# The odd units of a weight stream issued by GpSimd, the even ones by SyncE, in a hybrid conv and SSD block on eight cores

## The chip, the cores and the metric
One Trainium2 chip, all eight cores, no exchange between them: each core computes 32 of the 256 positions and reads the whole weight set for itself. The metric is the device time of the slowest core in microseconds.

## The reference
One layer over 256 positions of width 2048, all float32. x is normalised (RMSNorm) and multiplied by one projection `w_in`, whose columns feed two groups. The first is a gated linear unit, a causal depthwise convolution of 31 taps, LayerNorm and swish. The second is a Mamba-2 SSD group: causal convolution of 4 taps, SiLU, per-head decay, chunked scan, gate z, grouped RMSNorm. Then
```
mix = concat([u, y]) @ w_out          x = x + rmsnorm(mix)
h   = rmsnorm(x)
f   = (silu(h @ w_gate) * (h @ w_up)) @ w_down        x = x + rmsnorm(f)
```
with 5632 hidden columns in the feed-forward part. The inputs are about 200 MB of weights for each core, read once.

## The kernel before
The weights pass through `ring`, a tile of 8 slots (`SLOTS`) of 128 partitions x 4096 floats: a slot holds 2048 KB. The list `stream` (L238 to L248) holds 101 units in the order in which TensorE wants them, numbered from 0: 20 of the input projection (`MIX_ORDER`: column blocks, glu, c, z), 8 of `w_out` (n = 20 to 27), 48 of `w_ffn` (n = 28 to 75, the last 16 of 1536 KB), 20 of `w_down` (n = 76 to 95), 3 of 1024 KB (`w_last`, n = 96 to 98) and 2 of 512 KB (`w_end`, n = 99 and 100).

SyncE's program (L279 to L289) issues, on its own queue, the two halves of x, the small dt weights and then the units in order. Unit n goes to slot n % 8. From n = 8 on SyncE first waits until `multiplied` is at least n - 7, that is until TensorE has used unit n - 8, whose slot it takes. Each slot has its own semaphore `unit_loaded`, on which TensorE waits before it uses a unit. So at most 8 units are issued and not used up, all in one queue.

TensorE's program is the other side of this: for each unit it waits for the landing, multiplies, and counts `multiplied` up. Its order around the stream is written out by hand: transposes of x, 20 units of the projection with the convolutions and the scan's products among them (L833 to L861), 8 units of `w_out` (L899), the norm with a wait for VectorE and ScalarE, three passes of the feed-forward (L933), then `w_down` (L953) in the same order as the list, with the last row of weights cut in two halves so that ScalarE and VectorE can work on one while the other comes. VectorE and ScalarE do norms, convolutions and gates.

GpSimd's program (L295 to L331) only makes constants: memsets, masks, then a copy of the dt weights that waits for their transfer (L327), and the product `skip` (L331), its last instruction. It issues no transfer. ScalarE's queue has three small loads at the start and half of the output at the end.

Of the kernel before, what the change touches and what calls it, by code (L numbers as in the profile page):

```python
# [30 lines left out]
WH = WIN // P  # L31
# [24 lines left out]
SLOTS = 8  # L56
# [38 lines left out]
def build(nc, x_win, x_own, params, post, w_dt, w_glu, w_c, w_blocks, w_z, w_out, w_ffn, w_down, w_last, w_end, out):  # L95
    ctx = ExitStack()
    with ctx:
# [12 lines left out]
        def keep(name, shape):  # L110
            return sb(name, shape)[0]

        def sem(name):
            return ctx.enter_context(nc.semaphore(name))

        ring = keep("ring", [P, SLOTS, UNIT])
# [74 lines left out]
        unit_loaded = [sem(f"unit_loaded{i}") for i in range(SLOTS)]  # L191
        multiplied = sem("multiplied")
        x_loaded = [sem(f"x_loaded{i}") for i in range(WH)]
# [36 lines left out]
        def pcol(name, i, n=1):  # L230
            return par[:, PAT[name] + i:PAT[name] + i + n]

        def over(ap, n):

            return ap.unsqueeze(2).to_broadcast([P, ap.shape[1], n])


        stream = [({"glu": w_glu, "c": w_c, "block": w_blocks, "z": w_z}[kind][n], UNIT) for kind, n in MIX_ORDER]  # L238
# [3 lines left out]
        for w, (_, width), k in zip(w_ffn, PASSES, PASS_K):  # L242
            AT_FFN.append(len(stream))
            stream += [(w[n], k * 2 * TILES * width) for n in range(KC // k)]
# [33 lines left out]
        @block.sync  # L278
        def _(sp):  # L279
            for h in range(WH):  # L280
                sp.dma_start(x_rows[:, h, :], x_win[h * P:(h + 1) * P, :]).then_inc(x_loaded[h], 16)
            sp.dma_start(dt_cols[:, :, :], w_dt).then_inc(dtw_loaded, 16)
            for n, (src, size) in enumerate(stream):
                if n >= SLOTS:
                    sp.wait_ge(multiplied, n - SLOTS + 1)
                sp.dma_start(ring[:, n % SLOTS, 0:size], src).then_inc(unit_loaded[n % SLOTS], 16)
            sp.wait_ge(out_made, 1)
            sp.dma_start(out[:, 0:RW // 2], h_row[:, 0:RW // 2]).then_inc(stored, 16)
            sp.wait_ge(stored, 16 * 2)  # L289
# [4 lines left out]
        @block.gpsimd  # L294
        def _(pool):  # L295
            pool.memset(eps, EPS).then_inc(eps_set, 1)
            for table, value in ((ident, 0.0), (later, 1.0), (same_token, 0.0), (seen, 1.0), (delta, 0.0), (of_tile, 0.0)):
                pool.memset(table[:], value).then_inc(blank, 1)
            pool.memset(dt_w[:, :, :], 0.0).then_inc(dtw_blank, 1)
            pool.memset(ones[:, :], 1.0).then_inc(consts, 1)  # L300
            pool.memset(mean_w[:, :], 1.0 / DC).then_inc(consts, 1)
            pool.memset(x_pad[:, :, 0:TAPS4 - 1], 0.0).then_inc(consts, 1)
            pool.wait_ge(blank, 6)
            pool.affine_select(out=ident[:, :], in_=ident[:, :], compare_op=ALU.not_equal, fill=1.0, base=0,
                               pattern=[[-1, P]], channel_multiplier=1).then_inc(consts, 1)

            pool.affine_select(out=later[:, :], in_=later[:, :], compare_op=ALU.is_gt, fill=0.0, base=0,
                               pattern=[[-1, P]], channel_multiplier=1).then_inc(consts, 1)

            pool.affine_select(out=seen[:, :], in_=seen[:, :], compare_op=ALU.is_ge, fill=0.0, base=P - OWN,  # L310
                               pattern=[[1, OWN]], channel_multiplier=-1).then_inc(consts, 1)

            pool.affine_select(out=delta[:, :], in_=delta[:, :], compare_op=ALU.not_equal, fill=1.0, base=OWN - P,
                               pattern=[[-1, OWN]], channel_multiplier=1).then_inc(consts, 1)

            pool.affine_select(out=of_tile[:, :, :], in_=of_tile[:, :, :], compare_op=ALU.not_equal, fill=1.0, base=0,
                               pattern=[[-1, TILES], [0, OWN]], channel_multiplier=1).then_inc(consts, 1)

            for j in range(TILES):
                if j:  # L320
                    pool.wait_ge(consts, CONSTS - TILES + j)
                pool.affine_select(out=same_token[:, :, :], in_=same_token[:, :, :], compare_op=ALU.not_equal, fill=1.0,
                                   base=-j * OWN, pattern=[[0, TILES], [-1, OWN]], channel_multiplier=1).then_inc(consts, 1)

            pool.wait_ge(dtw_blank, 1)
            pool.wait_ge(dtw_loaded, 16)
            pool.tensor_copy(dt_w[:, :, 0:HEADS], dt_cols[:, :, :]).then_inc(dtw_padded, 1)  # L327

            pool.wait_ge(consts, CONSTS)
            pool.wait_ge(par_loaded, 16)  # L330
            pool.tensor_tensor(skip[:, :, :], over(pcol("d_skip", 0, HEADS), OWN),  # L331
                               delta[:, :].unsqueeze(1).to_broadcast([P, HEADS, OWN]), ALU.mult).then_inc(skip_made, 1)

        @block.scalar
        def _(act):
# [107 lines left out]
            def row_squares(n, part, rows):  # L443

                sums, _, _ = row_stat(n)
                width = rows.shape[1]
                act.activation(sq_work[:, part * width:(part + 1) * width], rows, ACT.Square,  # L447
                               accum_out=sums[:, part:part + 1]).then_inc(sums_squared, 1)

            def row_root(n):  # L450
                _, rms, _ = row_stat(n)
                act.wait_ge(sums_joined, n + 1)
                act.activation(rms, ps[:, STAT_BANKS[n], n:n + 1], ACT.Sqrt, bias=eps, scale=1.0 / D).then_inc(rms_made, 1)
# [593 lines left out]
```

## Time and profile before
| | us |
|---|---|
| median of 3 runs | 608.82 |
| lowest and highest run | 605.8, 620.16 |
| span of the profiled execution, slowest core (core 1) | 611.2 |
| spans of all cores in it | 601.2 to 611.2 |
| TensorE busy | 385.5 (63%) |
| chain that ended last: transfers | 69% |

The profiled execution is known by its span alone, 611.2 us from the first to the last instruction; its own device time, with what lies around the span, is not given beside it. The three timed runs are other executions. The page of the profile has six parts: busy time of each engine; the span in 40 slices with the granted TensorE clock and the bytes moved; the queues; the chain that ended last; the costliest groups; and the transfers from issue to landing.

### The profile page before, as it was taken

How to read it: one execution, taken by the hardware profiler on the slowest of the kernel's cores; microseconds unless marked ns; L12 is line 12 of the kernel's file. 1: busy time of each engine (PE TensorE's matmuls, PEld its weight loads, DVE VectorE, ACT ScalarE, POOL GpSimd, SP SyncE). 2: the span in 40 equal slices, each digit the busy share in tenths (PEclk: the TensorE clock that was granted, in tenths of full speed). 3: DMA queues.
4: the chain of work that ended last, by engine and by line, in shares of the span. 5: the costliest groups of instructions: out<-in, count | busy, mean ns of one | idle time of the engine just before them, and what ended most of it. 6: DMA issues, size and time to landing. Idle time of an engine off the chain costs nothing.

```text
span 611.2 us, 5545 instructions; the slowest of 8 cores (601.2 to 611.2 us)
## 1 busy us (share of the span) xinstructions
PE 385.5 (63%) x2541; PEld 171.0 (28%) x2541; DVE 63.5 (10%) x117; ACT 54.3 (9%) x107; POOL 5.5 (1%) x26
## 2 busy tenths in 40 slices
PE   2899999999954655546346364654544564545555
PEld 2758667687611101000011010111101221212222
DVE  1241111574301000000000000000000000000001
ACT  4232112211401100000000000000000100000000
POOL 3000000000000000000000000000000000000000
PEclk9999999999986657567776766576777557566658
DMA  8999999999999999999999999999999999999981
GB/s 263 336 338 335 333 341 340 332 340 338 339 339 342 321 341 342 339 345 336 344 337 342 336 341 338 341 335 335 343 343 342 340 342 333 342 336 342 337 287 47
DMA packets 15583, 200.49 MB, mean 328 GB/s; under 512 B 1732, under 2 KB 2244, under 8 KB 2632
## 3 DMA queue, kind: packets, MB, share of 16 engines
q1 hardware_dynamic: 15120, 199.50, 96.5%
q10 hardware_dynamic: 440, 0.64, 0.3%
q8 instruction: 20, 0.33, 0.2%
q14 instruction: 3, 0.02, 0.0%
HBM read 199.87 MB, written 0.26 MB: 327 GB/s over the span
## 4 chain that ended last, share of the span: by engine, by line
DMA 69%; PE 29%; ACT 1%; DVE 1%; issue 0%; DVEq 0%; SPq 0%
DMA ring<-in_w_ffn 36%; DMA ring<-in_w_down 22%; PE ps L766 14%; DMA ring<-in_w_out 5%; PE ps L744 5%; DMA ring<-in_w_end 4%; PE ps L942 3%; PE ps L884 2%; DMA x_rows<-in_x_win 2%; PE ps L821 1%; PE ps L754 1%; PE ps L789 1%; ACT x_t L356 0%; ACT xs_t L345 0%; PE ps L721 0%
## 5 line engine op out<-in xcount | busy, mean ns | idle before, releaser
L942 PE MATMUL ps<-ring,h_t 128*32 128x512 f32 (+1 forms) x768 | 140.2, 873 | 128.4 <-DMA ring<-in_w_ffn 127.6
L884 PE MATMUL ps<-ring,hid_t 128*32 128x256 f32 x704 | 71.8, 575 | 61.7 <-DMA ring<-in_w_down 59.0
L942 PEld LDWEIGHTS ps<-ring,h_t 128*32 128x32 f32 x768 | 26.3, 143 | 239.3 <-DMA ring<-in_w_ffn 188.4
L766 PE MATMUL ps<-x_t,ring 128*128 128x256 f32 x384 | 84.7, 380 | 0.0
L766 PEld LDWEIGHTS ps<-x_t,ring 128*128 128x128 f32 x384 | 72.4, 190 | 12.0 <-issue 2.5
L884 PEld LDWEIGHTS ps<-ring,hid_t 128*32 128x32 f32 x704 | 29.6, 153 | 104.2 <-DMA ring<-in_w_down 56.4
L681 DVE TENSOR_TENSOR hidden<-ps,silu_gate 128x512 f32<-128x512 f32 (+1 forms) x3 | 1.9, 646 | 268.7 <-PE ps L942 268.7
L744 PE MATMUL ps<-ring,x_t 128*64 128x512 f32 x128 | 28.3, 595 | 0.0
L475 ACT ACTIVATE silu_gate<-ps 128x512 f32<-128x512 f32 (+1 forms) x3 | 1.7, 562 | 243.7 <-PE ps L942 243.7
L884 PE MATMUL ps<-ring,y_t 128*32 128x512 f32 x64 | 11.8, 878 | 12.5 <-DMA ring<-in_w_out 12.5
L572 DVE SCALAR_TENSOR_TENSOR xs_t<-x_pad,par,xs_t 128x256 f32<-128x256 f32 x24 | 11.6, 484 | 47.7 <-ACT x_pad L378 47.2
L688 DVE TENSOR_TENSOR scaled<-ps,post_g 128x256 f32<-128x256 f32 x2 | 0.8, 424 | 133.8 <-ACT sq_work L447 133.8
L447 ACT ACTIVATE sq_work<-ps 128x256 f32<-128x256 f32 (+1 forms) x3 | 1.4, 456 | 150.6 <-PE ps L884 150.6
L744 PEld LDWEIGHTS ps<-ring,x_t 128*64 128x64 f32 x128 | 8.8, 137 | 17.7 <-issue 17.7
L712 PE MATMUL ps<-ident,x_rows 128*128 128x128 f32 x32 | 5.6, 350 | 12.7 <-DVE x_rows L493 12.7
L545 DVE TENSOR_TENSOR taps_prod<-u_near,par 128x992 f32<-128x992 f32 x8 | 9.5, 1190 | 3.5 <-ACT u_near L406 3.3
L549 DVE TENSOR_REDUCE u<-taps_prod 128x32 f32<-128x992 f32 x8 | 9.5, 1186 | 0.3
L376 ACT ACTIVATE xs_t<-ps,par 128x256 f32<-128x256 f32 x8 | 4.5, 566 | 46.7 <-PE ps L766 46.7
L712 PEld LDWEIGHTS ps<-ident,x_rows 128*128 128x128 f32 x32 | 5.0, 184 | 13.0 <-issue 11.0
L884 PEld LDWEIGHTS ps<-ring,y_t 128*32 128x32 f32 x64 | 2.2, 138 | 20.7 <-DMA ring<-in_w_out 13.4
L821 PE MATMUL ps<-ring,x_t 128*32 128x256 f32 x128 | 7.5, 381 | 0.0
L884 PE MATMUL ps<-ring,u 128*32 128x512 f32 x64 | 7.5, 595 | 0.0
(149 smaller groups left out, 145.6 us busy)
## 6 DMA issues: line engine op xcount, KB each, us to landing
ring<-in_w_ffn SPq DMA_DIRECT2D x32, 2048.0 KB, 47.2
ring<-in_w_down SPq DMA_DIRECT2D x20, 2048.0 KB, 47.5
ring<-in_w_ffn SPq DMA_DIRECT2D x16, 1536.0 KB, 35.5
ring<-in_w_glu SPq DMA_DIRECT2D x8, 2048.0 KB, 38.1
ring<-in_w_out SPq DMA_DIRECT2D x8, 2048.0 KB, 34.9
ring<-in_w_blocks SPq DMA_DIRECT2D x6, 2048.0 KB, 34.0
ring<-in_w_z SPq DMA_DIRECT2D x4, 2048.0 KB, 29.8
ring<-in_w_c SPq DMA_DIRECT2D x2, 2048.0 KB, 34.2
```

What stands on the lines that cost most here:

```text
L376: act.activation(dst, src, ACT.Identity, bias=pcol("xb", i), scale=pcol("xw", i * TAPS4 + TAPS4 - 1)).then_inc(x_first, 1)
L545: dve.tensor_tensor(taps_prod[:, :, :], windows(u_near[:, b, at:at + 1], [1, OWN], [1, TAPS]), pcol("dw_w", b * TAPS, TAPS).unsqueeze(1).t ...
L549: dve.tensor_reduce(u[:, b, :], taps_prod[:, :, :], AXIS_X, ALU.add).then_inc(conv_done, 1)
L572: dve.scalar_tensor_tensor(dst, x_pad[:, m % 2, k:k + WIN], pcol("xw", i * TAPS4 + k), dst, ALU.mult, ALU.add).then_inc(x_tap, 1)
L712: last = pe.transpose(ps[:, q, i * P:(i + 1) * P], x_rows[:, h, (k0 + i) * P:(k0 + i + 1) * P], ident[:, :])
L744: last = pe.matmul(near_tile(NB * g + b, j), x_t[:, k, WIN - NEAR:WIN], w[:, i, g, b, j, :], start=(k == 0), stop=(k == KC - 1))
L754: last = pe.matmul(near_tile(C_BANK, j)[:, 0:CW], x_t[:, k, WIN - NEAR:WIN], w[:, i, j, :], start=(k == 0), stop=(k == KC - 1))
L766: last = pe.matmul(ps[:, block_bank(m), 0:WIN], w[:, b, k, :], x_t[:, k, :], start=(k == 0), stop=(k == KC - 1))
L789: last = pe.matmul(ps[:, LN_BANK, at:at + OWN], mean_w[:, :], src[:, b, :], start=(b == 0), stop=(b == CB - 1))
L821: last = pe.matmul(tile(Z_BANK, j)[:, 0:GPT * GW], x_t[:, k, WIN - OWN:WIN], w[:, i, j * GPT * GW:(j + 1) * GPT * GW], start=(k == 0), sto ...
L884: last = pe.matmul(tile(bank, j)[:, 0:width], chunk, w[:, i, j, b, :], start=(first and i == 0), stop=(final and i == len(chunks) - 1))
L942: last = pe.matmul(tile(pass_banks(i)[g], j)[:, 0:width], h_t[:, k, :], w[:, q, g, j, :], start=(k == 0), stop=(k == KC - 1))
```

## The change
SyncE skips the units of odd number. GpSimd issues them on its own queue, behind its constants and behind a wait for the second half of x, with the same condition on `multiplied`. Slots, semaphores, sizes, order of use and every other engine's program stay.
```diff
             for n, (src, size) in enumerate(stream):
+                if n % 2:
+                    continue
                 if n >= SLOTS:
                     sp.wait_ge(multiplied, n - SLOTS + 1)
                 sp.dma_start(ring[:, n % SLOTS, 0:size], src).then_inc(unit_loaded[n % SLOTS], 16)
@@
                                delta[:, :].unsqueeze(1).to_broadcast([P, HEADS, OWN]), ALU.mult).then_inc(skip_made, 1)
+            pool.wait_ge(x_loaded[WH - 1], 16)
+            for n in range(1, len(stream), 2):
+                src, size = stream[n]
+                if n > SLOTS:
+                    pool.wait_ge(multiplied, n - SLOTS + 1)
+                pool.dma_start(ring[:, n % SLOTS, 0:size], src).then_inc(unit_loaded[n % SLOTS], 16)
```

## Rows read from the trace of the kernel before

**Rows 1.** The fastest core: span and mean granted TensorE clock.
```profile
core 5: 601.2 us, clock 0.760
```
**Rows 2.** The page: head, engines' busy time, bytes in 40 slices, bytes in all.
```profile
span 611.2 us, 5545 instructions; the slowest of 8 cores (601.2 to 611.2 us)
PE 385.5 (63%) x2541; PEld 171.0 (28%) x2541; DVE 63.5 (10%) x117; ACT 54.3 (9%) x107; POOL 5.5 (1%) x26
...
GB/s 263 336 338 335 333 341 340 332 340 338 339 339 342 321 341 342 339 345 336 344 337 342 336 341 338 341 335 335 343 343 342 340 342 333 342 336 342 337 287 47
...
q1 hardware_dynamic: 15120, 199.50, 96.5%
```
**Rows 3.** The page: chain that ended last, share of the span by engine and by line.
```profile
DMA ring<-in_w_ffn 36%; DMA ring<-in_w_down 22%; PE ps L766 14%; DMA ring<-in_w_out 5%; PE ps L744 5%; DMA ring<-in_w_end 4%; PE ps L942 3%; PE ps L884 2%; DMA x_rows<-in_x_win 2%; PE ps L821 1%; PE ps L754 1%; PE ps L789 1%; ACT x_t L356 0
```
**Rows 4.** Stretches of core 1: length, busy us, granted clock, DMA share, GB/s.
```profile
0.00:132.70 132.70, 118.98 (x604) 83.21 (x608) 38.99 (x73) 33.40 (x65) 5.48 (x26) 1.00 0.99 328
7.00:14.30 7.30, 3.27 (x16) 3.28 (x16) 1.45 (x2) 4.20 (x5) 1.40 (x2) 1.00 0.99 308
14.30:21.20 6.90, 4.21 (x51) 2.86 (x49) 4.44 (x7) 3.60 (x15) 0.01 (x1) 1.00 1.01 323
21.20:35.70 14.50, 14.50 (x73) 12.57 (x69) 4.84 (x21) 3.86 (x7) 0.00 (x0) 1.00 1.01 345
202.10:437.00 234.90, 126.39 (x656) 24.16 (x660) 1.38 (x2) 2.39 (x4) 0.00 (x0) 0.64 1.00 339
437.00:575.00 138.00, 69.79 (x639) 25.27 (x631) 0.56 (x1) 2.47 (x4) 0.00 (x0) 0.67 1.00 340
591.00:596.00 5.00, 2.98 (x32) 1.34 (x28) 0.00 (x0) 0.00 (x0) 0.00 (x0) 0.50 0.53 208
596.00:605.70 9.70, 6.97 (x90) 3.24 (x85) 0.06 (x1) 0.48 (x2) 0.00 (x0) 0.84 0.11 46
```
**Rows 5.** Who waited for whom: total us, times, longest.
```profile
PE ps L942 <- DMA ring<-in_w_ffn: 127.6, 46, 5.2
PE ps L884 <- DMA ring<-in_w_down: 59.0, 20, 4.7
```
**Rows 6.** The waits of SyncE's queue.
```profile
SPq L286 <- PE ps L942: 260.5, 48, 10.4
SPq L286 <- PE ps L884: 135.1, 25, 8.0
```
**Rows 7.** Line 286 from 200 to 575 us: ns of one issue, min/median/max; then landing.
```profile
L286 SPq DMA_DIRECT2D ring<-in_w_ffn x40: 327/328/328, 205.8 to 434.7; - x40
...
DMA to landing us min/median/max: 30.6/46.4/48.9
```
**Rows 8.** Issues: count, KB each, median us to landing; first unit and parameters.
```profile
ring<-in_w_blocks SPq DMA_DIRECT2D x1, 2048.0 KB, 18.2
par<-in_params ACTq DMA_DIRECT2D x1, 221.0 KB, 7.6
```
**Rows 9.** Timeline: start us, us, engine, line; at the start.
```profile
2.18 0.64 SPq L286 DMA_DIRECT2D ring<-in_w_blocks  x1
7.04 1.91 ACT L345 ACTIVATE xs_t<-x_rows 128x2048 f32<-128x2048 f32 x1 [3.28 <-DMA x_rows<-in_x_win]
13.26 1.05 POOL L331 TENSOR_TENSOR skip<-par,delta 128x512 f32<-128x512 f32 x1
21.20 7.17 PE L766 MATMUL ps<-x_t,ring 128*128 128x256 f32 x32
```
**Rows 10.** Ends of the chains: start us, us; core 1, then core 5.
```profile
581.20 24.35 DMA ring<-in_w_end
605.69 0.67 PE ps L884 x8
...
555.94 36.72 DMA ring<-in_w_last
592.79 3.64 PE ps L884 x32
```

## The prediction
> **What bounds the kernel now.** I read the page's head and its 40 slices first. TensorE is busy for 63% of 611.2 us, the other engines for 10% and less, but the bytes flow at one level, 321 to 345 GB/s, from the third slice to the 38th [rows 2]. The chain that ended last is made of ring transfers for `w_ffn`, `w_down` and `w_out` [rows 3]. Two stages show. Up to about 160 us TensorE works without a break (the chain has the lines of the projection there) and the transfers run at full share beside it. From 202 to 575 us TensorE is busy for a little over half of each stretch, at a granted clock of 0.64 to 0.67 (between the levels of 1.2 and 2.4 GHz), while the transfers hold a share of 1.00 at 339 to 340 GB/s [rows 4]; it waits 127.6 us for `w_ffn` and 59.0 us for `w_down` [rows 5]. A slower clock costs nothing here.
>
> SyncE is no bound: one issue takes 0.33 us and a landing comes 46.4 us later [rows 7], which is 7 to 8 units of 6.2 us (2.10 MB by 340 GB/s). It spends its time waiting for TensorE to free a slot [rows 6]. The queue is thus filled as far as the slots allow, and was so before the change. The 199.5 MB of its queue [rows 2] by 340 GB/s make 586.8 us of the span of 611.2.
>
> The last part of the span is different. From 591 to 596 us only 208 GB/s flow and from 596 to 605.7 us only 46 [rows 4]: most of the transfer is over and a few late rows are awaited. Those 1.49 MB would take 4.4 us at 340 GB/s and take 14.7, so **unevenness costs 10.3 us** on core 1. Core 5 has a span of 601.2 us, 10.0 less [rows 1]; its last chain leaves the transfers at 592.7 us, core 1's at 605.6 [rows 10].
>
> **The change, part by part.** *50 issues leave SyncE, 51 stay.* 50 x 0.33 us = 16 us of a queue that waits for TensorE for hundreds: worth nothing.
>
> *50 issues and 47 waits for a slot join GpSimd's queue, behind its constants.* Its last instruction, at 13.26 for 1.05 us [rows 9], ends at 14.3 us; the new wait for x is over by then (ScalarE squares the second half at 12.4 us). Nothing else of GpSimd comes behind the waits, so none of its work is held up; it is idle for the rest. No row has a transfer issued by GpSimd. Its issue could cost from 0.33 us (SyncE's) to whatever; it decides only above 12.3 us, the time in which one odd unit and one even one pass at 340 GB/s. I take a few us at most, hidden below three other units in flight.
>
> A rule that speaks against the change: the Trainium skill, "SBUF — State Buffer", on the shared port of VectorE and GpSimd, says that descriptors of a GpSimd transfer can't be written while VectorE runs certain two-port operations. If it bit for all of VectorE's 63.5 us [rows 2], the sum would still not move: 39.0 of them lie before 132.7 us, in many short operations, and from 202 to 437 us VectorE is busy for 1.4 us [rows 4].
>
> *The start.* Unit 0 is issued at 2.18 us and lands 18.2 us later, at 20.4 [rows 8, 9]; TensorE takes it at 21.20 [rows 9]. From about 14.5 us unit 1 now shares the engines with it. The first slice moves 263 GB/s over 15.3 us [rows 2], 4.0 MB: x and its companions with 2.7 (their sizes in the kernel) and 1.3 of unit 0's 2.1. With an even share the missing 0.8 MB take 5 us instead of 2.5, and the slowest rows, which now need 5.9 us more, up to 11.8. I take a landing 3 us later, so TensorE starts 2 us late (ends: 0 and 5). That eats a reserve and not the end: 328 GB/s over 132.7 us [rows 4] are 43.5 MB, less 2.7 of x and small loads 19.4 units landed, while 14 are used and 22 issued. So 2.6 units, 16 us of transfer, are still queued at the tightest place, and being 5 us late leaves 11.
>
> *The middle.* Two queues share the engines. How, the start lets one guess: the parameters (221 KB, ScalarE's queue) take 7.6 us to land, beside the first half of x (1024 KB, SyncE's queue), which ScalarE starts to square at 7.04 us [rows 8, 9]. Both have 128 rows, one is 4.6 times smaller, and they end together: turns go by the row. Ring rows are equal in both queues, so units n and n+1 should now land together, in pairs every 12.3 us, the even one 6 us later than before. TensorE is busy for 126.4 of 234.9 us in the first feed-forward stretch [rows 4], so 3.3 us for a unit of 6.2; a pair is done 6.6 us after landing; slots come free 6.2 and 3.3 us later than now, on average 4.8 us or 0.8 unit of some 7 in flight. The engines never run dry. Cost 0. *Were the share uneven*, the odd units would arrive late, SyncE's queue would be stopped by the slots after at most four units, and the other would have the engines: the bytes in total are the same, and so is the end.
>
> *The rate with two queues* is the unknown with the largest price, as no row has two queues with large rows. I take 340 GB/s (no change), as the engines already have share 1.00. The nearest rows on both sides are 345 GB/s (21.2 to 35.7 us) and 323 (14.3 to 21.2) [rows 4]: over 199.5 MB -8.5 us and +30.8 us.
>
> *The end.* The even list has 1 MB more in its last part (n = 96, 98, 100 against 97, 99), so either queue may finish last. If the odd ones do, TensorE has 97, 98, 99 and 100 together behind the last landings instead of 0.67 us of work [rows 10]: up to 1.3 us more. I take +0.7 (ends 0 and 1.3).
>
> **Sum:** 0 + 0 + 0 + 0.7 on a span of 611.2, so 611.9. The profiled execution's own device time isn't shown; the median of the runs, 608.8, lies 2.4 below its span. The same 0.1% on the median gives 609.5 us.
>
> **Rivals.** *A, slower: the late rows get later.* The end waits for the slowest of the transfer engines, 10.3 us on core 1. Descriptors that GpSimd writes must be fetched by the engines from somewhere; if that loads some engines more than others, their lag over 590 us grows from 1.7% of it. It decides (over 2%, 12.2 us) once the lag more than doubles; tripled it gives +20.6, 629 us. For it: the end already hangs on the slowest engine. Against it: one descriptor for a 16 KB row is little. The Trainium skill, "DMA: Bandwidth & Descriptors", section "Latency and other measured facts", says that two of the 16 engines are usually slower and guesses contention by GpSimd's descriptor rings as the cause; here the lag is there though GpSimd issues nothing, so the rows show at least another cause. Chance 0.12.
>
> *B, slower: the rate falls* to the 323 GB/s of the short stretch: +30.8, 640 us. For it: the 308 GB/s from 7 to 14.3 us, where two queues are active; against it: those are small rows, and 323 stands where only one queue works. 0.04. *C: GpSimd's issue takes more than 12.3 us a unit*: at 13 us, 50 x 13 = 650. 0.02.
>
> *D, faster: with two queues the engines even out.* Core 1 ends like core 5: -10.0, 599 us, still within 2%; only with 345 GB/s beside it, -18.5, 590. 0.07 for the first, 0.04 for the second.
>
> *E: the split doesn't show*, as one queue is served ahead of the other: units land in another order, the time stays at 609. 0.11, beside 0.60 for the forecast.
>
> **The numbers.** 2% of 608.8 is 12.2 us (596.6 to 621.0), about what a measurement of this kernel can tell from no change. Within it lie the forecast, E and the first of D: 0.78. Faster by over 2%: 0.04. Slower: A, B and C, 0.18. The range takes in most of D's first case and A up to a lag more than doubled: 601 to 625.
>
> **What would show it.** Right: a GpSimd queue with about half of the 199.5 MB; 335 to 342 GB/s in the middle slices; TensorE's waits for `w_ffn` half as many and twice as long; GpSimd's and SyncE's queues waiting for TensorE. The median landing time stays near 46 us. A shows as more slices below 300 GB/s at the end, B as a lower level in all slices, C as gaps in the DMA share with GpSimd's queue not waiting for TensorE. The forecast falls if the transfer share leaves 1.00 between 20 and 575 us, or the level moves by more than 7 GB/s.

## The result and the profile after

The changed kernel takes 608.37 us (median of 20 runs, 607.05 to 618.36); the kernel before, in 20 runs beside it, 606.15 us. The ratio is **1.004, 95% interval 1.0022 to 1.0058**: about 2.4 us slower (1.3 to 3.5), clear of noise and far inside 2%. A few executions, in which the cores of one die run some per cent longer, are left out of all ratios. The forecast was 609.5 us with +0.1%. In each of these 20 runs the device time lies 1.7 to 2.0 us above the slowest core's span.

The page of the changed kernel: its head, the bytes in 40 slices, the queues, the chain.
```profile
span 606.6 us, 5545 instructions; the slowest of 8 cores (600.5 to 606.6 us)
PE 368.6 (61%) x2541; PEld 177.0 (29%) x2541; DVE 63.7 (11%) x117; ACT 54.4 (9%) x107; POOL 32.8 (5%) x76
...
GB/s 244 312 337 339 335 327 345 322 348 338 345 324 350 343 337 350 335 350 340 348 337 350 332 354 340 343 338 346 335 344 344 343 346 338 341 348 336 348 310 77
...
q1 hardware_dynamic: 7920, 101.45, 49.5%
q0 software_dynamic: 7200, 98.05, 47.1%
...
DMA ring<-in_w_ffn 41%; DMA ring<-in_w_down 15%; PE ps L774 12%; DMA ring<-in_w_out 8%; DMA ring<-in_w_last 6%; PE ps L752 5%; PE ps L950 3%; PE ps L892 3%; DMA x_rows<-in_x_win 2%; PE ps L762 1%; PE ps L829 1%; PE ps L720 0%; ACT xs_t L353
```
The change does what it says: half of the bytes of [rows 2] now come by a second queue, GpSimd's, and the chain is still one of ring transfers [rows 3]. Who waited for whom, and how long the new issues take:
```profile
POOL ring L340 <- PE ps L950: 255.6, 24, 12.7
...
PE ps L950 <- DMA ring<-in_w_ffn: 126.0, 23, 7.2
...
PE ps L892 <- DMA ring<-in_w_down: 64.0, 10, 8.2
```
The issues at line 340 (ns of one, min/median/max):
```profile
L340 POOL DMA_DIRECT2D ring<-in_w_ffn x24: 527/527/530, 177.2 to 437.4; - x24
```
TensorE's 46 waits of 127.6 us for `w_ffn` have become 23 waits of 126.0 us, the 20 for `w_down` have become 10 [rows 5]: the units land in pairs. GpSimd issues in 0.53 us (SyncE: 0.33, [rows 7]) and, like SyncE's queue [rows 6], waits for TensorE to free slots. The same two stretches as in [rows 4], changed kernel, core 3 (length; busy us of PE, PEld, DVE, ACT and POOL; granted clock, DMA share, GB/s):
```profile
202.10:437.00 234.90, 121.51 (x676) 29.13 (x680) 4.33 (x8) 5.60 (x11) 10.54 (x20) 0.67 1.00 343
437.00:575.00 138.00, 65.49 (x663) 26.34 (x655) 0.56 (x1) 2.47 (x4) 6.55 (x13) 0.70 1.00 343
```
The share stays 1.00 and the level 343 GB/s. That looks like a gain over 339 to 340, and is none: see the first two experiments.

The end is where the traces differ in kind. The last pieces of the chain on core 0 of the changed kernel (start us, us, what):
```profile
550.04 41.32 DMA ring<-in_w_down
591.37 0.14 issue
591.50 7.88 PE ps L892 x88
599.39 0.02 issue
599.41 0.92 ACT sq_work L455 x4
```
Before, the last wait was for the small units and 8 to 32 matmuls stood behind it [rows 10]. On this core and three others of the eight it is now for unit 95, the last of 2048 KB, in GpSimd's queue; 88 matmuls in 7.9 us follow without a wait, since the units behind it have landed meanwhile. ScalarE then squares both halves of the row in one go (0.92 us), while before the first half was done ahead of the last landing. This chain isn't the rule: in the repeated profile of the changed kernel (experiment 2) no core's chain ends at unit 95; there 8 to 48 matmuls stand behind the last wait.

How much of that is loss? The chain can't say, as the transfers behind unit 95 were still running during the matmuls. So I took from the landing records of each core **the time from the landing of the last weights to that of the last output**:

| kernel | us, 8 cores | mean |
|---|---|---|
| before | 5.20 to 5.77 | 5.47 |
| before, repeated | 5.21 to 5.68 | 5.29 |
| changed | 5.65 to 6.57 | 5.79 |
| changed, repeated | 5.63 to 6.77 | 5.90 |

The end costs 5.85 - 5.38 = **0.5 us**. 0.7 was forecast. The split kernel has the longer end in both of its profiles, with and without the chain above.

### The profile page after: what moved, and what is told of

Same layout as the page of the kernel before. It is cut to its first block, busy times and chain, and to the rows that moved or that the text cites. A ratio compares the mean times of both kernels' runs of the same rounds, so it can differ in the third digit from the quotient of the medians.

```text
span 606.6 us, 5545 instructions; the slowest of 8 cores (600.5 to 606.6 us)
## 1 busy us (share of the span) xinstructions
PE 368.6 (61%) x2541; PEld 177.0 (29%) x2541; DVE 63.7 (11%) x117; ACT 54.4 (9%) x107; POOL 32.8 (5%) x76
## 4 chain that ended last, share of the span: by engine, by line
DMA 71%; PE 26%; issue 1%; ACT 1%; DVE 0%; DVEq 0%; SPq 0%
DMA ring<-in_w_ffn 41%; DMA ring<-in_w_down 15%; PE ps L774 12%; DMA ring<-in_w_out 8%; DMA ring<-in_w_last 6%; PE ps L752 5%; PE ps L950 3%; PE ps L892 3%; DMA x_rows<-in_x_win 2%; PE ps L762 1%; PE ps L829 1%; PE ps L720 0%; ACT xs_t L353 0%; PE ps L729 0%; PE ps L848 0%
## 5 line engine op out<-in xcount | busy, mean ns | idle before, releaser
L950 PE MATMUL ps<-ring,h_t 128*32 128x512 f32 (+1 forms) x768 | 133.6, 862 | 126.8 <-DMA ring<-in_w_ffn 126.0
L892 PE MATMUL ps<-ring,hid_t 128*32 128x256 f32 x704 | 59.7, 511 | 66.1 <-DMA ring<-in_w_down 64.0
L950 PEld LDWEIGHTS ps<-ring,h_t 128*32 128x32 f32 x768 | 30.5, 155 | 226.4 <-DMA ring<-in_w_ffn 150.7
L774 PE MATMUL ps<-x_t,ring 128*128 128x256 f32 x384 | 86.8, 387 | 6.6 <-DMA ring<-in_w_blocks 6.6
L774 PEld LDWEIGHTS ps<-x_t,ring 128*128 128x128 f32 x384 | 73.8, 194 | 19.3 <-DMA ring<-in_w_blocks 6.7
L340 POOL DMA_DIRECT2D ring<-in_w_ffn x24 | 12.7, 527 | 253.0 <-PE ps L950 219.1
L720 PE MATMUL ps<-ident,x_rows 128*128 128x128 f32 x32 | 7.3, 422 | 13.3 <-DVE x_rows L501 13.3
L340 POOL DMA_DIRECT2D ring<-in_w_down x10 | 5.3, 528 | 108.2 <-PE ps L892 71.7
L720 PEld LDWEIGHTS ps<-ident,x_rows 128*128 128x128 f32 x32 | 6.5, 226 | 13.7 <-issue 12.5
## 6 DMA issues: line engine op xcount, KB each, us to landing
ring<-in_w_ffn SPq DMA_DIRECT2D x16, 2048.0 KB, 42.3
ring<-in_w_ffn POOLq DMA_DIRECT2D x16, 2048.0 KB, 44.9
ring<-in_w_down SPq DMA_DIRECT2D x10, 2048.0 KB, 42.3
```

Of the source, the lines that this page charges most:

```text
L340: pool.dma_start(ring[:, n % SLOTS, 0:size], src).then_inc(unit_loaded[n % SLOTS], 16)
L720: last = pe.transpose(ps[:, q, i * P:(i + 1) * P], x_rows[:, h, (k0 + i) * P:(k0 + i + 1) * P], ident[:, :])
L774: last = pe.matmul(ps[:, block_bank(m), 0:WIN], w[:, b, k, :], x_t[:, k, :], start=(k == 0), stop=(k == KC - 1))
L892: last = pe.matmul(tile(bank, j)[:, 0:width], chunk, w[:, i, j, b, :], start=(first and i == 0), stop=(final and i == len(chunks) - 1))
L950: last = pe.matmul(tile(pass_banks(i)[g], j)[:, 0:width], h_t[:, k, :], w[:, q, g, j, :], start=(k == 0), stop=(k == KC - 1))
```

## The experiments

Three groups of four kernels ran, each group on a chip of its own and beside 29 to 35 runs of the kernel before. The chips were restless: the median of before was 612.5, 616.5 and 617.1 us, so the intervals are about 0.5% wide to each side, more than the loss itself. Where they can't decide, stretches, landing records and the spans of the single cores come in. Three theories of the loss: **E**, the end (pairs land late together); **S**, the start (unit 0 shares the engines, fewer bytes early); **F**, a cost of GpSimd's kind of queue. In experiments 3 to 7 and 9 to 11 `by_other(n)` names the units of the second issuer; SyncE issues the others, and each issuer has semaphores of its own. Code is cut at `...`.

### 1. The kernel before, repeated (no edit)


> The kernel before, unchanged, as a run of its own: what the chip of these runs shows for it, and how far two sets of the same kernel lie apart. Every theory: a ratio between 0.998 and 1.002, middle stretches at 339 to 340 GB/s, and the device time 1.7 to 2.0 us above the slowest core's span.

Measured: ratio 0.9994 (0.9943 to 1.0045). Level of the middle on core 0 of this run:
```profile
0.00:35.70 35.70, 22.56 (x132) 19.41 (x132) 10.74 (x30) 13.25 (x27) 5.49 (x26) 1.00 0.95 306
35.70:202.00 166.30, 148.88 (x935) 94.34 (x938) 49.12 (x80) 35.07 (x67) 0.00 (x0) 0.95 1.00 341
202.00:575.00 373.00, 198.43 (x1351) 51.24 (x1343) 1.94 (x3) 4.86 (x8) 0.00 (x0) 0.67 1.00 342
```
All eight cores show 341 to 343 GB/s from 202 to 575 us, not the 339 to 340 I expected. One queue reaches the level that the changed kernel had; 2 to 3 GB/s are the difference of two executions or chips.

### 2. The changed kernel, repeated (no edit)


> The changed kernel, unchanged, on the same chip. Expected: ratio 1.002 to 1.006 as measured. If the second queue really raises the level of the middle, its stretch from 202 to 575 us shows some 343 GB/s against 340 of the kernel before on this chip; if that was only another chip, both show the same.

Measured: ratio 1.0006 (0.9961 to 1.0051), which takes in both the first result and none. Core 0, same chip as above:
```profile
0.00:35.70 35.70, 21.45 (x123) 18.63 (x124) 8.96 (x23) 13.25 (x27) 8.41 (x30) 1.00 0.96 299
35.70:202.00 166.30, 146.90 (x913) 94.77 (x915) 47.96 (x81) 31.85 (x60) 6.87 (x13) 0.95 1.00 338
202.00:575.00 373.00, 182.44 (x1316) 54.73 (x1311) 4.89 (x9) 8.08 (x15) 16.93 (x32) 0.71 1.00 341
```
340 to 342 GB/s on the eight cores: the second queue raises nothing. Averaged over the cores, 0 to 575 us: 337.9 against 338.9 GB/s, 0.6 MB less or 1.7 us, over half of it before 103 us. That is the size of the missing rest of the loss, but the cores of one run scatter by 1.1 GB/s (standard deviation).

### 3. One unit by GpSimd
```diff
+        def by_other(n):
+            return n == 37
...
+                if by_other(n):
+                    continue
```


> GpSimd issues a single unit of the 101 (n = 37), SyncE all others in order. Theory F, that a GpSimd queue costs a fixed time wherever it is used (outside the span or at its ends): the whole loss, ratio 1.003 to 1.005, and a device time further above the span than before's. Theories S (late start) and E (late end): 1.000 within 0.002.

Measured: ratio 0.9955 (0.9895 to 1.0015). No fixed cost shows; F in that form falls: its 1.003 to 1.005 lie outside. The ratio rests on 5 executions of this kernel.

### 4. The start in order
```diff
+            return n % 2 == 1 and n >= SLOTS
```


> SyncE issues units 0 to 7 in order, GpSimd the odd ones from 9 on, so that the start is that of the kernel before. Theory S, that the loss comes from the start (unit 0 shares the engines, 313 GB/s instead of 345 from 21 to 36 us, some 2 us in all): the loss goes, ratio 1.000 or, with a level of 343 GB/s in the middle, down to 0.995. Theory E (the end, where units land in pairs): the loss stays, 1.003 to 1.005. Theory F: it stays as well.

Measured: ratio 0.9995 (0.9945 to 1.0045), the end 5.46 us (last weights to last output), 338.6 GB/s up to 575 us against 338.9 (before) and 337.9 (changed) on this chip. The bytes lean to S, the ratio leaves it open; the spans of the cores say more (*The sum*, below). The tail is split here as in the changed kernel, yet the end is nearly that of the kernel before.

### 5. The tail in order
```diff
+            return n % 2 == 1 and n < 92
```


> The changed kernel, but from n = 92 on SyncE issues every unit in order, so that the last nine land one behind the other. Theory E (the last pairs land together, and on half of the cores TensorE then works 6 to 8 us behind the landing of the last 2 MB unit while nothing is left to wait for): the chain ends as before's, with 0.7 to 3.7 us of TensorE behind the last landing on every core, and the time falls 2 to 3 us below the changed kernel's, ratio 0.996 to 1.001. Theories S and F: no change to the changed kernel, ratio about 1.003.

Measured: ratio 1.001 (0.9966 to 1.0053); last weights to last output 5.44 us on average, that of the kernel before. The end is in order again, as E says; the 2 to 3 us that I put on it can't be there, since the whole end is 0.5.

### 6. Start and tail in order
```diff
+            return n % 2 == 1 and SLOTS <= n < 92
```


> As the one before, and units 0 to 7 in order on SyncE too: only n = 8 to 91 are split over the queues. Theory E: the same as with the tail alone, ratio 0.996 to 1.001. Theory S: 1 to 2 us better than with the tail alone. If the middle had a gain of its own from two queues (343 against 340 GB/s), this kernel would show it: ratio 0.990 to 0.995; the repeated run of before had 342 GB/s with one queue, so I expect none.

Measured: ratio 0.992 (0.9887 to 0.9953), a gain that no theory gives, with 340 GB/s from 202 to 575 us, no more than one queue has.

### 7. ScalarE as the second issuer from n = 36
```diff
+            return n % 2 == 1 and n >= 36
...
             for i, (_, width) in enumerate(PASSES):
+                act_issues(0 if i == 0 else AT_FFN[i - 1] + 23, AT_FFN[i] + 23)
                 act.wait_ge(gate_done, i + 1)
...
+            act_issues(AT_FFN[-1] + 23, len(stream))
```


> From n = 36 on ScalarE, not GpSimd, issues the odd units (ScalarE's own work placed as before, its issues between); before that SyncE issues all. Theory E holds for any second queue: pairs land together, the end of the chain on some cores is a 2 MB unit of w_down with 80 to 88 matmuls behind it, ratio 1.002 to 1.006. Theory F (it is GpSimd's kind of queue that costs): this end isn't seen, ratio 1.000.

Measured: ratio 0.9964 (0.9912 to 1.0015), so not the 1.002 and more that E was to give. The chain on core 2:
```profile
547.97 43.47 DMA ring<-in_w_down
591.44 0.14 issue
591.58 8.57 PE ps L903 x120
600.15 0.02 issue
600.18 0.92 ACT sq_work L457 x4
```
Three cores show this picture, as with GpSimd's queue, so it comes from two queues and not from their kind. But last weights to last output is 5.35 us: a long run of matmuls at the end of the chain isn't yet a cost.

### 8. All units by GpSimd
```diff
-                if n % 2:
+                if True:
...
-            for n in range(1, len(stream), 2):
+            for n in [n for n in range(len(stream)) if True]:
                 src, size = stream[n]
-                if n > SLOTS:
+                if n >= SLOTS:
```


> GpSimd issues all 101 units, SyncE none; the start is 13 us later for unit 0, as GpSimd comes to it behind its constants. One queue, so in order. Theory E: an end like before's. Rivals A and C of the prediction (late rows get later with descriptors from GpSimd; an issue longer than the transfer): twice as much of either as in the changed kernel, a level below 335 GB/s or a tail of over 20 us. My expectation: the late start alone, 6 to 13 us, ratio 1.010 to 1.022, with 340 to 342 GB/s in the middle.

Measured: ratio 1.002 (0.9984 to 1.0056). Two stretches of core 3:
```profile
0.00:35.70 35.70, 15.76 (x96) 13.27 (x97) 6.32 (x10) 9.35 (x20) 10.67 (x34) 0.95 0.78 222
202.00:575.00 373.00, 204.62 (x1297) 51.66 (x1297) 3.48 (x7) 7.13 (x12) 33.77 (x64) 0.61 1.00 341
```
Averaged over the cores the first stretch moves 242.8 GB/s instead of 299.0 (kernel of 1), 2.0 MB or 5.9 us less; the middle has 341 GB/s, the end is before's (5.29 us). A queue of GpSimd's alone keeps the level, and its late rows are not later: 3.2 to 7.9 us from the mean to the last of the 16 landings of the last unit, against 2.0 to 10.5 in the profile of before. Rivals A and C and theory F fall with it. That the time rises by 3.4 us at most, where the start alone was to cost 6, is a miss. Part came back behind the start: from 35.7 to 202 us this kernel moves 341 GB/s, that of experiment 7 on the same chip 337 to 338; why is open.

### 9. Start and tail in order, again


> The kernel that split only n = 8 to 91, once more on other chips, beside the three below: its ratio of 0.992 was seen once. If it is real (the middle split gains by itself), 0.989 to 0.996 again; if it came from the spread of those runs, which both theories E and S say (they give it 0.998 to 1.000), the interval takes in 1.000.

Measured: ratio 0.9979 (0.9928 to 1.0029). The 0.992 is not confirmed; no version here is shown to beat the kernel before. The intervals of 6 and 9 overlap, so a small gain isn't excluded either.

### 10. Groups of four
```diff
+            return (n // 4) % 2 == 1
```


> The changed kernel with the queues changing every four units instead of every one ((n // 4) % 2 on GpSimd), a suspected cost made larger: eight units land nearly together, and a slot comes free later. Theory E: TensorE's waits grow fewer and longer, and the reserve of slots shrinks by some 3 units instead of 0.8; where the transfer share stays 1.00 the middle costs nothing, and the end costs 3 to 10 us: ratio 1.005 to 1.02. If it falls below a share of 1.00 in the middle, above 1.02. Theory F (kind of queue alone): as the changed kernel, 1.003.

Measured: ratio 1.0004 (0.9962 to 1.0045). The chain on core 2:
```profile
554.96 39.67 DMA ring<-in_w_down
594.63 0.14 issue
594.77 6.47 PE ps L900 x88
601.24 0.02 issue
601.27 0.92 ACT sq_work L463 x4
```
All eight chains end like this, and last weights to last output is 7.37 to 9.69 us, 8.16 on average: **2.8 us more** than before's 5.38, about six times the changed kernel's 0.5. So the mechanism of E is real and grows with the size of the bunch. The ratio was expected at 1.005 or more and isn't resolved: 2.8 us are 0.46%, the edge of the interval. On core 0 TensorE waits 20 times for `w_ffn`, up to 11.4 us, and the middle keeps a level of 339 to 341 on all cores. The bunches reach TensorE in the projection too: every core waits for a glu unit near 50 us and for a column block near 60, 2.5 to 6.6 us each time.

### 11. Only the tail split
```diff
+            return n % 2 == 1 and n >= 84
```


> Only the odd units from n = 84 on are issued by GpSimd, the rest in order by SyncE: the end of the changed kernel alone. Theory E: the whole loss, ratio 1.002 to 1.006, and on some cores the chain's last transfer is the 2 MB unit of w_down with 80 to 88 matmuls behind it. Theory S: none, 1.000 within 0.002, whatever the chain shows.

Measured: ratio 1.0006 (0.9962 to 1.005). Core 0:
```profile
556.36 38.88 DMA ring<-in_w_down
595.24 0.14 issue
595.38 8.40 PE ps L900 x120
```
Last weights to last output: 6.08 us on average, 6.7 to 7.3 on the four cores whose chain ends in 120 matmuls and 5.2 to 5.4 on the others. A split tail alone can make an end as long as the changed kernel's. It doesn't always: experiments 4 and 7 have split tails too, and ends of 5.46 and 5.35 us. Whether it makes the whole loss, as E was to say, the ratio leaves open.

### 12. Each unit in two halves, one by each queue
```diff
-                sp.dma_start(ring[:, n % SLOTS, 0:size], src).then_inc(unit_loaded[n % SLOTS], 16)
+                h = size // 2 if n >= SLOTS else size
+                sp.dma_start(ring[:, n % SLOTS, 0:h], src[:, 0:h]).then_inc(unit_loaded[n % SLOTS], 16)
...
+            for n in range(SLOTS, len(stream)):
+                src, size = stream[n]
+                pool.wait_ge(multiplied, n - SLOTS + 1)
+                pool.dma_start(ring[:, n % SLOTS, size // 2:size], src[:, size // 2:size]).then_inc(half_loaded[n % SLOTS], 16)
...
+                if n >= SLOTS:
+                    pe.wait_ge(half_loaded[n % SLOTS], 16 * (n // SLOTS))
```


> From n = 8 on each unit is cut into two halves of its columns, one issued by SyncE and the other by GpSimd (rows of 8 KB instead of 16): two queues as in the changed kernel, but units land in order, one by one, and GpSimd issues twice as often, at 0.53 us. Theory E: the end is that of the kernel before (0.7 to 3.7 us of TensorE behind the last landing), ratio 0.998 to 1.002. Theory F or rival A (descriptors from GpSimd make late rows later): the loss stays or doubles, 1.003 to 1.008.

Measured: ratio 1.0128 (1.0076 to 1.018), the one clear loss of the study, against an expected 1.000. The end is in order again (5.42 us). The loss is the level, core 0:
```profile
202.00:575.00 373.00, 191.19 (x1247) 48.52 (x1251) 4.89 (x9) 7.45 (x14) 32.99 (x63) 0.67 1.00 334
```
333 to 335 GB/s on all cores, where experiments 10 and 11 on its chip have 337 to 341 (9 has 335 on two cores and 339 to 340 on six): 199.5 MB take 588.5 us at 339 and 597.3 at 334, 8.8 us more, about the 7.9 measured. The ratio rests on 6 executions. Rows of 8 KB instead of 16, or two queues writing to one slot at a time; not told apart.

## Why the prediction was right, and where not

*What bounds the kernel*: the stream at some 340 GB/s, before and after. Right; level and share stay within the bounds named. Single middle slices swing between 322 and 354 GB/s, wider than the 335 to 342 that were to show it.

*The issues moved*: worth nothing, right. (GpSimd's waits for a slot are 46, for n = 9 to 99, not 47.) GpSimd's 0.53 us lies near SyncE's 0.33 and far from 12.3 (rival C). Beside VectorE's work no gap in the share shows, not even with all units on GpSimd (1.00 from 35.7 us on); whether any issue was held up for a moment, the share can't tell.

*The start*: the size of the delay missed, and the reserve put too high. Unit 0 was to land 3 us later; over the eight cores it lands 19.1 us after its issue instead of 18.5, in the repeated pair 18.7 instead of 18.1: 0.6 us. TensorE was to start 2 us late, and does by the two profiled cores (23.36 against 21.20 us), but not for unit 0: it goes straight from the dt product to the first block.
```profile
21.50 1.93 PE L729 MATMUL ps<-x_t,dt_w 128*32 128x256 f32 x32 [0.83 <-ACT x_t L364]
23.36 7.17 PE L774 MATMUL ps<-x_t,ring 128*128 128x256 f32 x32
```
Core 3 of the kernel before starts at 22.58, core 0 at 24.09 (23.45 after): cores of one run differ by more than the shift. Over the eight cores TensorE takes unit 0 at 23.63 instead of 22.48 us, in the repeated pair at 21.88 instead of 22.21, so no delay is shown.

The prediction had 11 us of transfer still queued at the tightest place. At one place the pairs did reach TensorE, where it takes four z units in about 1.9 us each and then waits for the last column block, n = 19:
```profile
153.51 9.16 PE L774 MATMUL ps<-x_t,ring 128*128 128x256 f32 x32 [6.56 <-DMA ring<-in_w_blocks]
```
Five of the eight cores wait there, 1.9 to 6.7 us, and in the repeated profile all eight, 2.5 to 6.9 us; no core of the kernel before does. The share stays 1.00 from 160 to 202 us, so no transfer is seen to stop for it; what the wait costs at the end isn't shown.

*The middle*: right in the sum, cost 0. Pairs landed; the waits for `w_ffn` are half as many and twice as long. For `w_ffn` units of 2048 KB the landing medians are 42.3 us (SyncE) and 44.9 (GpSimd), 47.2 before; 46 was expected to stay. They are shorter since slots come free later and units are issued later, which the prediction itself had, at 4.8 us on average.

*The rate*: 0, right, shown by 1 and 2. A first look at the two profiles alone, 343 against 340, would have said +1%.

*The end*: +0.7 with ends at 0 and 1.3; measured 0.5, with the mechanism as written (the odd list finishes last, several units are together behind the last landing) and one part not named, the two squares of ScalarE. Profiles of kernels whose last units are in order show 5.29 to 5.58 us, the changed kernel's two 5.79 and 5.90.

*The sum*: +0.7 us against a measured 2.4 (1.3 to 3.5), so it is short by 1 to 3 us. That 609.5 lies only 1.1 us from 608.37 is luck: the 608.8 that it stands on was 2.7 us above the 606.15 of the 20 runs, and the change was put 1.5 too low.

0.5 is shown at the end. For the rest the single cores say more than the ratios, which hang on the one slowest core of eight. Each execution has the span of every core. I take the median span of four cores of a die, for the die that is done first, and compare the medians over the executions that the ratios count, on the same chip (in brackets a 95% interval by resampling). This measure was chosen after the runs; the expectations were for ratios.

| kernel | units 0 to 7 | last units | us more than before |
|---|---|---|---|
| changed, repeated (2) | split | split | 2.3 (1.3 to 4.1) |
| tail in order (5) | split | in order | 1.5 (0.2 to 2.8) |
| groups of four (10) | split in fours | split in fours | 2.1 (0.8 to 3.5) |
| start in order (4) | in order | split | 0.2 (-0.7 to 1.4) |
| start and tail in order (6) | in order | in order | -1.6 (-3.0 to -0.2) |
| the same, again (9) | in order | in order | -0.3 (-1.9 to 1.8) |
| ScalarE from n = 36 (7) | in order | split | -1.4 (-2.7 to -0.2) |
| only the tail split (11) | in order | split | 0.8 (-0.7 to 2.8) |
| one unit by GpSimd (3) | in order | in order | 0.2 (-0.7 to 4.2) |
| all by GpSimd (8) | in order, late | in order | 0.3 (-0.7 to 1.5) |
| before, repeated (1) | in order | in order | 0.6 (-0.6 to 4.1) |
| halves (12) | in order | halves | 10.0 (8.4 to 11.3) |

The pairs that differ by the start alone, each on one chip, are 2 and 4, 2.1 us apart (0.9 to 4.0), and 5 and 6, 3.1 (1.7 to 4.5). So most of the loss comes with the split of the first eight units: theory S, a term that the prediction held to be eaten by the reserve and put at 0. How the split costs it stays open. That unit 0 comes later is not enough, as with all units by GpSimd it comes later still, and only 0.3 us are lost. At hand are the 0.6 MB fewer bytes up to 575 us, over half of them in the first 103 us, and the wait for n = 19; neither is shown to be the cause.

No rival came true: A and C fell by experiment 8, B by 1 and 2, D as the time rose (the cores' spans lie closer together than before, 6.1 us against 10.0, but 5.0 in the kernel before repeated), E since landings and waits show the split plainly.

## What to carry to other kernels

Where one queue already keeps the transfers at share 1.00 and as many units in flight as the slots allow, a second queue brings no bytes, only another order of landing: units come in bunches. In the middle that is free as long as slots stay queued; at the end it costs what TensorE must still do behind the last landing, 0.5 us for pairs and 2.8 for groups of four. The split of the first eight units costs more, some 2 us by the two pairs above. So keep the first and the last units in order on one queue. Compare the level of two kernels on the same chip before calling 1% a gain.

## What was unexpected of the hardware

The granted TensorE clock was higher with bunched units: a mean over eight cores of 0.792 in both profiles of the changed kernel against 0.758 and 0.762 for the kernel before, and 0.747 with all units in order on GpSimd; from 202 to 575 us TensorE is busy for 182 us instead of 198 (experiments 1 and 2). It does the same work with longer rests and longer runs. In the middle it bought nothing.

In the projection, where TensorE hardly rests, the clock does decide. In the profile of experiment 11 the cores were not granted the same; core 0, then core 3:
```profile
103.00:202.00 99.00, 83.54 (x647) 52.93 (x645) 37.41 (x57) 23.08 (x44) 0.00 (x0) 0.94 1.00 338
103.00:202.00 99.00, 97.78 (x632) 65.42 (x635) 35.88 (x53) 20.70 (x39) 0.00 (x0) 0.81 0.95 308
```
Two cores with 0.92 and 0.94 move 338 GB/s and have spans of 609.0 us; six with 0.81 move 303 to 314 and have 610.2 to 618.0. On the six TensorE is busy for 97.8 of 99 us, the share is 0.94 to 0.98, and the stream loses 2.4 to 3.5 MB in the stretch, which would be 7 to 10 us at 340 GB/s (an estimate from these levels; the spans differ by 1 to 9).

Cutting the units in two lowered the level from about 339 to 334 GB/s (experiment 12), at a DMA share of 1.00 in both: the share doesn't tell that a stream runs below its rate.
